# Eight-core decoder layer: the first two pool groups projected with channels on partitions, their two- and four-token means formed as shifted sums on VectorE

## The edit

Groups 0 and 1 (windows of two and four tokens) no longer have `pp` and `band` steps. Their projection (`pq`, `pq4`) has the weights as the stationary operand and 512 tokens as columns, so that channels lie on partitions at once; there are four such steps of eight products for each group and half. ScalarE copies each result in float32 to `sg_t` (group 0) or to rows of `t12_t` (group 1). VectorE forms group 0 as one difference of neighbouring tokens (`diff`), and group 1 as two additions of shifted rows and one combined multiply and add (`diff4`), after a copy of the three tokens before; these write `T2` in bfloat16. The factors 1/2 and 1/4 go into the folded pool map. The order of the pool steps and the shares dealt to the last attention rounds change with it. Groups 2 and 3 keep their steps.

```diff
@@ -172,6 +172,10 @@
         return [[("v", b, g, pr)] for pr in range(8)]
 
     def pool_units(self, b, hf, g):
+        if g == 0:
+            return [[("pq", b, hf, cc, tq), ("diff", b, hf, cc, tq)] for cc in range(2) for tq in range(2)], []
+        if g == 1:
+            return [[("pq4", b, hf, cc, tq), ("diff4", b, hf, cc, tq)] for cc in range(2) for tq in range(2)], []
         proj = [[("pp", b, hf, g, gi)] for gi in range(4)]
         band = [[("band", b, hf, g, cc, tq)] for cc in range(2) for tq in range(2)]
         return proj, band
...
@@ -220,7 +224,7 @@
         inv = [[[("rden", b, hp, q)] for q in range(4)] for hp in range(2)]
         mul = [[[("att", b, hp, q)] for q in range(4)] for hp in range(2)]
         mixed = self.pooled(pj, bd)
-        tail = [[f for u in mixed[a:z] for f in u] for a, z in ((0, 3), (3, 6), (6, 9), (9, 12), (12, 14), (14, 16))]
+        tail = [[f for u in mixed[a:z] for f in u] for a, z in ((0, 3), (3, 5), (5, 7), (7, 8), (8, 10), (10, 12))]
         for i in range(4):
             tail[2 + i].append(inv[0][i])
             if i < 3:
...
@@ -239,10 +243,8 @@
 
     def pooled(self, pj, bd):
 
-        out = [[u] for u in pj[0]]
-        for g in range(1, 4):
-            out += [[p, d] for p, d in zip(pj[g], bd[g - 1])]
-        return out
+        out = [[u] for u in pj[0]] + [[p, q] for p, q in zip(pj[2], pj[1])]
+        return out + [[p, d] for p, d in zip(pj[3], bd[2])]
 
     def attention(self, b, fills):
         values = {ph: self.v_units(b, ph // 2 + 1) for ph in (1, 3)}
...
@@ -791,6 +800,15 @@
 
     def sg(self, off, n):
         return self.part(self.sg_t[:], 2048, off, [[1, n]])
+
+    def hist(self, cc):
+        return self.cT_t[:, 4 + cc, 0:1]
+
+    def hist4(self, cc):
+        return self.part(self.cT_t[:], 16, 1 + 3 * cc, [[1, 3]])
+
+    def row4(self, n, off, w):
+        return self.part(self.t12_t[:], 2048, 640 * (n % 3) + off, [[1, w]])
 
     def ps(self, bk, off, dims, p0=0, n=P):
         return self.part(self.psum[bk][:], 512, off, dims, p0, n)
...
@@ -993,6 +1011,15 @@
                               [(m.hT[:, kk, tk:tk + 128], m.w(sl, kk, 0, 256)) for kk in range(KC)])
             ins.then_inc(m.full[t.bank], 1)
 
+        elif k in ("pq", "pq4"):
+            _, b, hf, cc, tq = s
+            sl = landed(("pi", b, hf, 1 if k == "pq4" else 0))
+            h_ready(b, 2 * hf + tq)
+            t = opened((s, 0))
+            t0 = hf * HALF + tq * 512
+            product(m.psum[t.bank][:, :], [(m.w(sl, kk, cc * 128, 128), m.hT[:, kk, t0:t0 + 512])
+                                           for kk in range(KC)]).then_inc(m.full[t.bank], 1)
+
         elif k == "band":
             _, b, hf, g, cc, tq = s
             pe.wait_ge(m.c2_landed, 32)
...
@@ -1033,7 +1060,10 @@
         elif k == "close":
             _, b, hf, mo, tt = s
             sl = landed(("fo", b, hf, mo // 2))
-            for g in range(4):
+            for cc in range(2):
+                pe.wait_ge(m.diff_ready, c.value["diff", ("diff", b, hf, cc, tt)])
+                pe.wait_ge(m.diff_ready, c.value["diff", ("diff4", b, hf, cc, tt)])
+            for g in range(2, 4):
                 for cc in range(2):
                     in_sbuf((("band", b, hf, g, cc, tt), 0))
             t = opened((s, 0))
...
@@ -1217,6 +1247,29 @@
                 act.wait_ge(m.taken[t.bank], t.taken)
                 nc.scalar.copy(m.uh_t[:, g, :], m.u_t[:, g % 2, 8, :]).then_inc(m.uh_ready, 1)
 
+        elif k == "pq":
+            _, b, hf, cc, tq = s
+            if b + hf > 0:
+                t = c.bank[last_up(b, hf), 1]
+                act.wait_ge(m.taken[t.bank], t.taken)
+            else:
+                act.wait_ge(m.pg_ready, 1)
+            t = filled((s, 0))
+            if hf == 0 and tq == 1:
+                if b > 0:
+                    act.wait_ge(m.diff_ready, c.value["diff", ("diff", b - 1, 1, cc, 0)])
+                act.wait_ge(m.cond_ready, 1)
+                nc.scalar.copy(m.hist(cc), m.psum[t.bank][:, 511:512])
+            nc.scalar.copy(m.sg(cc * 1024 + tq * 512, 512), m.psum[t.bank][:, :]).then_inc(m.taken[t.bank], 1)
+
+        elif k == "pq4":
+            _, b, hf, cc, tq = s
+            n = 2 * cc + tq
+            t = filled((s, 0))
+            if n == 3:
+                act.wait_ge(m.diff_ready, c.value["diff", ("diff4", b, hf, 0, 0)])
+            nc.scalar.copy(m.row4(n, 3, 512), m.psum[t.bank][:, :]).then_inc(m.taken[t.bank], 1)
+
         elif k == "band" and c.taker[s] == "act":
             _, b, hf, g, cc, tq = s
             t = filled((s, 0))
...
@@ -1226,6 +1279,7 @@
         elif k == "gate":
             _, b, hf, mo, tt = s
             si = 2 * tt
+            act.wait_ge(m.diff_ready, c.value["diff", ("diff4", b, hf, 1, 1)])
             if mo > 0:
                 t = c.bank[("gate", b, hf, mo - 1, tt), 2]
                 act.wait_ge(m.taken[t.bank], t.taken)
...
@@ -1429,13 +1483,63 @@
                 m.attT[:, hp, q * 512:q * 512 + 512], m.t1(hp * 4096 + q * 512, [[1, 512]]),
                 m.t1(hp * 4096 + 2048 + q * 512, [[1, 512]]), ALU.mult).then_inc(m.att_ready, 1)
 
+        elif k == "diff":
+            _, b, hf, cc, tq = s
+            in_sbuf((("pq", b, hf, cc, 0), 0))
+            in_sbuf((("pq", b, hf, cc, tq), 0))
+            u, o = cc * 1024 + tq * 512, cc * 1024 + tq * 512
+            if tq == 1:
+                nc.vector.tensor_tensor(m.t2(o, [[1, 512]]), m.sg(u - 1, 512), m.sg(u, 512),
+                                        ALU.subtract).then_inc(m.diff_ready, 1)
+            else:
+                if hf == 1:
+                    in_sbuf((("pq", b, 0, cc, 1), 0))
+                nc.vector.tensor_tensor(m.t2(o, [[1, 1]]), m.hist(cc) if hf == 1 else m.sg(u, 1), m.sg(u, 1), ALU.subtract)
+                nc.vector.tensor_tensor(m.t2(o + 1, [[1, 511]]), m.sg(u, 511), m.sg(u + 1, 511),
+                                        ALU.subtract).then_inc(m.diff_ready, 1)
+
+        elif k == "diff4":
+            _, b, hf, cc, tq = s
+            n = 2 * cc + tq
+            first = hf == 0 and tq == 0
+            in_sbuf((("pq4", b, hf, cc, tq), 0))
+            if n >= 2:
+                dve.wait_ge(m.diff_ready, c.value["diff", ("diff4", b, hf, 0, n - 2)])
+            done = c.value["shift", s] - (5 if first else 3)
+            v, total, out = nc.vector, m.ybs_f[:, n % 2, :], (2 + cc) * 1024 + tq * 512
+            if first:
+                v.memset(m.row4(n, 0, 3), 0.0).then_inc(m.shift_done, 1)
+            else:
+                dve.wait_ge(m.cond_ready, 1)
+                v.tensor_copy(m.row4(n, 0, 3), m.hist4(cc) if tq == 0 else m.row4(n - 1, 512, 3)).then_inc(m.shift_done, 1)
+            dve.wait_ge(m.shift_done, done + 1)
+            v.tensor_tensor(total, m.row4(n, 2, 512), m.row4(n, 1, 512), ALU.add).then_inc(m.shift_done, 1)
+            dve.wait_ge(m.shift_done, done + 2)
+            v.tensor_tensor(total, total, m.row4(n, 0, 512), ALU.add).then_inc(m.shift_done, 1)
+            if hf == 0 and tq == 1:
+                v.tensor_copy(m.hist4(cc), m.row4(n, 512, 3))
+            dve.wait_ge(m.shift_done, done + 3)
+            c0 = 16 if first else 0
+            ins = v.scalar_tensor_tensor(m.t2(out + c0, [[1, 512 - c0]]), m.row4(n, 3 + c0, 512 - c0), -3.0,
+                                         m.ybs_f[:, n % 2, c0:512], ALU.mult, ALU.add)
+            if first:
+                dve.wait_ge(m.c1_landed, 64)
+                lead = m.ybs_f[:, n % 2, 0:16]
+                v.tensor_tensor(lead, lead, m.row4(n, 3, 16), ALU.add).then_inc(m.shift_done, 1)
+                dve.wait_ge(m.shift_done, done + 4)
+                v.scalar_tensor_tensor(lead, lead, 4.0, m.corr_t[:, 1, :], ALU.mult, ALU.mult).then_inc(m.shift_done, 1)
+                dve.wait_ge(m.shift_done, done + 5)
+                ins = v.scalar_tensor_tensor(m.t2(out, [[1, 16]]), m.row4(n, 3, 16), -4.0, lead, ALU.mult, ALU.add)
+            ins.then_inc(m.diff_ready, 1)
+
         elif k == "foldprep":
             dve.wait_ge(m.pg_landed, 16)
             dve.wait_ge(m.c1_landed, 64)
             for ec in range(2):
                 for g in range(4):
                     ins = nc.vector.tensor_scalar(m.pool_map(ec, g, 0, 256), m.sg(ec * 1024 + g * 256, 256),
-                                                  m.prm[:, 4, 2 * g + ec:2 * g + ec + 1], None, ALU.mult)
+                                                  m.prm[:, 4, 2 * g + ec:2 * g + ec + 1],
+                                                  1.0 / POOL_W[g] if g < 2 else 1.0, ALU.mult, ALU.mult)
             ins.then_inc(m.pg_ready, 1)
 
         elif k == "pp" and c.taker[s] == "dve":
...
@@ -1443,7 +1547,7 @@
             t = filled((s, 0))
             dve.wait_ge(m.fold_landed[g % 2], 32)
             for gg in (g - 2, g + 2):
-                if 0 <= gg < 4 and (hf == 1 or gg < g):
+                if 2 <= gg < 4 and (hf == 1 or gg < g):
```

(13 more changed lines are left out.)

## The computation

```python
POOL_WINDOWS = (2, 4, 8, 16)          # four groups of 256 channels

def causal_multiscale_pool(u):        # u: (B, S, G, C)
    uf = u.astype(jnp.float32)
    cs = jnp.cumsum(uf, axis=1)
    pos = jnp.arange(S)
    outs = []
    for g, w in enumerate(POOL_WINDOWS):
        csg = cs[:, :, g]
        lagged = jnp.pad(csg, ((0, 0), (w, 0), (0, 0)))[:, :S]
        count = jnp.minimum(pos + 1, w).astype(jnp.float32)[None, :, None]
        outs.append((csg - lagged) / count)
    return jnp.stack(outs, axis=2) - uf

h = x * (1.0 + sc1) + sh1
q, k, v, pool_in, ga, gb = jnp.split(h @ w_in[l], split_at, axis=-1)
...                                   # att: dilated window attention of q, k, v
branch_a = att @ w_branch_att[l]
pm = causal_multiscale_pool(pool_in.reshape(B, S, 4, 256))
pg = jnp.einsum('bsgc,gce->bsge', pm, w_pool_group[l]).reshape(B, S, 1024) * pool_scale[l]
merged = sigmoid(ga) * branch_a + sigmoid(gb) * (pg @ w_branch_pool[l])
x = layer_norm(DEEPNORM_ALPHA * x + g1 * (merged @ w_out[l]), ...)
...                                   # then the SwiGLU feed-forward part and its layer norm
```

## The kernel as it stood

| | |
|---|---|
| median of three runs | 1944.95 us |
| the profiled execution's own time | 1946.1 us |
| its span on the slowest core | 1945.0 us |
| TensorE (PE) busy | 1866.9 us, 96% |
| VectorE (DVE) busy | 884.9 us, 45% |
| ScalarE (ACT) busy | 752.3 us, 39% |
| share of TensorE in the chain that ended last | 88% |

### Profiler output for the unedited kernel

How to read it: one execution, slowest core, us unless ns; L and a number is a source line. 1 busy time by engine, 2 the same in 40 slices (tenths; PEclk the granted TensorE clock), 3 DMA queues, 4 the chain that set the end, 5 groups by cost and what they waited for, 6 DMA issues and landing times.

```text
span 1945.0 us, 32726 instructions; the slowest of 8 cores (1940.6 to 1945.0 us)
## 1 busy us (share of the span) xinstructions
PE 1866.9 (96%) x11346; PEld 976.3 (50%) x11520; DVE 884.9 (45%) x1446; ACT 752.3 (39%) x1308; POOL 328.3 (17%) x484
## 2 busy tenths in 40 slices
PE   2999999999999999999999999999999999999996
PEld 1566854444446444444455675444444654444444
DVE  1546653551325535534266655355232563552326
ACT  1565542641015326410267544255101542641036
POOL 1243000210014002100134300020000400201020
PEclk9999999999999999999999999999999999999998
DMA  9989554565455746667562224545454576459302
GB/s 197 212 114 157 109 130 71 76 88 75 68 86 101 160 99 120 95 112 161 78 119 56 34 45 99 107 76 75 68 86 68 92 162 124 77 78 153 62 1 87
DMA packets 60254, 193.44 MB, mean 99 GB/s; under 512 B 6976, under 2 KB 9024, under 8 KB 58816
## 3 DMA queue, kind: packets, MB, share of 16 engines
q0 software_dynamic: 38016, 136.20, 45.5%
q1 hardware_dynamic: 22080, 55.14, 9.7%
HBM read 300.24 MB, written 18.87 MB: 164 GB/s over the span
## 4 chain that ended last, share of the span: by engine, by line
PE 88%; DMA 3%; issue 3%; DVE 2%; ACT 2%; SPq 1%; POOL 0%; DVEq 0%; ACTq 0%; POOLq 0%
PE ps L890 58%; PE ps L1119 15%; PE ps L913 7%; DMA wring<-w_ada 2%; PE ps L1081 2%; PE ps L1067 1%; PE ps L965 1%; DMA t_t<-xT 1%; PE ps L939 1%; DVE T L1540 1%; DVE T L1533 1%; PE ps L1092 1%; PE ps L1007 1%; SPq L1640 1%; DMA wring<-w_qk 1%
## 5 line engine op out<-in xcount | busy, mean ns | idle before, releaser
L890 PE MATMUL ps<-T,wring 128*128 128x512 bf16 x3129 | 702.6, 379 | 4.3
L890 PEld LDWEIGHTS ps<-T,wring 128*128 128x128 bf16 x3200 | 312.2, 98 | 380.2 <-issue 5.4
L1119 PE MATMUL ps<-T,wring 128*128 128x512 bf16 (+1 forms) x1446 | 311.9, 372 | 4.5 <-DVE T L1547 2.8
L1311 ACT ACTIVATE sg_t<-ps 128x512 f32<-128x512 f32 x176 | 103.5, 596 | 529.0 <-PE ps L890 523.3
L1547 DVE TENSOR_TENSOR T<-ps,sg_t 128x512 bf16<-128x512 f32 x176 | 121.0, 691 | 408.8 <-PE ps L890 362.6
L1516 DVE SCALAR_TENSOR_TENSOR T<-ps,GA,T 128x512 f32<-128x512 f32 (+1 forms) x264 | 193.7, 734 | 201.7 <-PE ps L1119 154.8
L890 PE MATMUL ps<-hT,wring 128*128 128x512 bf16 x1008 | 230.0, 379 | 0.9
L1119 PEld LDWEIGHTS ps<-T,wring 128*128 128x128 bf16 x1472 | 144.0, 99 | 165.7 <-issue 7.5
L890 PE MATMUL ps<-wring,hT 128*128 128x256 bf16 x1792 | 207.3, 273 | 0.3 <-ACT u_t L1214 0.3
L890 PEld LDWEIGHTS ps<-wring,hT 128*128 128x128 bf16 x1792 | 177.6, 106 | 18.9 <-issue 0.4
L913 PE MATMUL ps<-hT,wring 128*128 128x512 bf16 x725 | 170.0, 382 | 12.0 <-DMA wring<-w_qk 6.6
(11 more groups left out here) (124 smaller groups left out, 1587.4 us busy)
## 6 DMA issues: line engine op xcount, KB each, us to landing
wring<-w_gate POOLq DMA_DIRECT2D x40, 512.0 KB, 6.8
wring<-w_up POOLq DMA_DIRECT2D x40, 512.0 KB, 8.3
T<-xT SPq DMA_DIRECT2D x32, 512.0 KB, 15.1
wring<-w_down POOLq DMA_DIRECT2D x32, 512.0 KB, 8.8
T<-xT SPq DMA_DIRECT2D x14, 1024.0 KB, 13.2
outT<-T SPq DMA_DIRECT2D x56, 256.0 KB, 5.1
wring<-w_ada POOLq DMA_DIRECT2D x24, 512.0 KB, 10.4
wring<-w_pi POOLq DMA_DIRECT2D x16, 512.0 KB, 6.2
```

The source lines that it names most:

```text
L890: ins = nc.tensor.matmul(out, lhsT, rhs, start=(i == 0), stop=(i == len(pairs) - 1))
L1119: ins = nc.tensor.matmul(m.psum[t.bank][:, 0:w], m.w(sl, kf, (mo % 2) * 128, 128), m.act(kf, c0, w), start=(kf == 0), stop=(kf == nf - 1))
L1311: nc.scalar.activation(m.sg_t[:, c.gate_place[s], :], m.psum[t.bank][:, :], AF.Silu).then_inc(m.taken[t.bank], 1)
```

## Timing with the edit

Run time went up by 0.97%.

The kernel became slower: a median of 1963.24 us (five runs) against 1945.03 us for the kernel before (five runs, the three of before among them), a ratio of 1.0097 with a 95% interval of 1.0084 to 1.0109. In some runs of either kernel one die runs at a lower clock, and the ratios leave these out. Removing the band products should have taken about 10.5 us off, so some 28.7 us came from elsewhere (1963.24 - 1945.03 + 10.5).

The account below looks back on a forecast made before the run. TensorE was taken to bound all four pool stretches. Removed band steps gain about 10.5 us, less 2 to 3 us of new TensorE idle, giving likeliest 1937 us, range 1932 to 1945.

Parts of the forecast that it names:

- The band products are worth 10.5 us: TensorE in the four pool stretches: 32 band steps of 0.33 us go, gaining about 10.5 us.
- The projection gains nothing: TensorE's projection step: sixteen 256-column products take 1.75 us, eight of 512 columns 1.73 us, so no gain.
- VectorE has 7 us more to do in each stretch: VectorE per pool stretch: about 12 us of new passes against some 5 us of evictions that leave.
- The order leaves slack: Pool stretches: banks, late-needed exponentials and norm steps spilling into the merge absorb VectorE's delays; only 2 to 3 us lost.
- VectorE would be nearly full in the first halves: First halves: VectorE about as loaded as TensorE, one to two microseconds of new TensorE idle each; less in second halves.
- The strongest way to slower: Four-token steps: strict VectorE order exposes passes and eviction, 16 times 2.7 us, 43 us, about 1977 us; chance 0.03.

## Review

### Why the prediction was wrong

The prediction said 1937 us, a gain of about 8 us, in a range of 1932 to 1945 us; measured were 1963.24 us against 1945.03 us, a loss of 18.2 us. That this is a change within 2%, to which it gave 0.96, says nothing for its mechanism, since the forecast gain lies there too.

The main cause: the four-token step (VectorE's short copy and three passes for group 1) holds VectorE for 2.5 us and waits in order for ScalarE's eviction of its row, the copy of the projection out of PSUM, while ScalarE's evictions wait in order behind work that needs VectorE. In the second halves this ring took 4.71 us a turn where TensorE brought two projections in 3.5 us, and VectorE's queue held evictions besides. In the first halves VectorE had as much to do as TensorE, and the additions that free the attention's banks stood behind the steps. TensorE then waited 22.6 us (1.8 us before) for these additions and for evictions, and its clock fell to the lower level in three of the four stretches. With the evictions moved to ScalarE and the step placed one pool unit later, and every pass kept, the kernel took 1939.44 us against 1945.09 us.

Point by point:

- *The band products are worth 10.5 us.* Right. With the passes cut to 16 columns (most of group 1's result left out) and the step later, the ratio was 0.9942, about 11 us (7 to 15 us by its interval), and the pool stretches were within 0.8 us of what TensorE needs.
- *The projection gains nothing.* Right: 1.72 us for eight wide products, 1.75 us for sixteen narrow ones.
- *VectorE has 7 us more to do in each stretch.* Right as a mean, 25.5 us in all or 6.4 us for each, but uneven: inside the stretches it was 6.6 and 7.5 us in the first halves and 1.8 and 1.9 us in the second. Three passes of 0.69 us made a step of 2.5 us, because a pass that needs the one before started 0.79 us after it.
- *The order leaves slack: eight banks of about 1.75 us each, exponentials needed two rounds later, norm steps that spill into the merge; 2 to 3 us are lost.* This step failed: about 28.7 us were lost. In the first halves some of the banks hold scores and attention outputs, a few tenths of a microsecond of TensorE's work each, and TensorE waited 7.8 us for the additions that free them. In the second halves the band steps follow soon after the projections and need their evictions. And a bank is no slack against a ring: there the lag grew with every turn, by 3.3 us in the first (6.8 less 3.5) and by 1.2 us in each of the two that follow (4.7 less 3.5).
- *VectorE would be nearly full in the first halves, hence a loss of 1 to 2 us in each, less in the second halves.* The premise held: VectorE was busy for 39.1 and 39.5 us of the first halves, where TensorE needs 39.0 and 38.7. The loss did not follow it: 6.6 and 8.4 us in the first halves, and as much, 7.6 and 7.7 us, in the second, where VectorE was busy for 29.3 of 42.7 us. So occupancy was the wrong measure there. With 32 evictions moved off VectorE its busy time in the stretches was that of the kernel before (118.8 and 119.3 us), and the time was still 1964.64 us (1947.59 us before on that chip), a ratio of 1.0082, because TensorE's evictions now waited on ScalarE, 12.3 us, behind norm outputs that waited for VectorE.
- *The strongest way to slower: the chain of each step exposed, 43 us, 1977 us.* It named strict order, and the loss was two thirds of its size, but TensorE never waited for a shifted sum; the time reached it through the evictions queued behind. That its size comes this near is luck.

Group 1 carries the loss. Group 0 changed alone, with one pass a step, gave a ratio of 0.9969. How the 28.7 us divide between ring, queue and clock is not settled to the microsecond: the step later alone gave back about 7 us, the evictions moved alone about 3 us, which the intervals do not separate from nothing, and both together about 25 us. By the stretches of one profiled core each, the step later alone shortened mainly the second halves (6.3 of 8.1 us) and the evictions moved alone only the first. No run changed ScalarE's order alone (its evictions ahead of the norm outputs); whether that opens the ring is not shown.

### What to carry to other kernels

Before moving work to an engine that is half idle, follow the new step once round: what it waits for, what that producer waits for in its own order, and whether this leads back to the engine itself; one turn of that ring must be shorter than the time in which TensorE brings the next unit. If it is longer, place the waiting step one unit later in the order and take evictions out of the queue in which it stands. Here the lighter queue alone left a ratio of 1.0082 and the later step alone 1.0059, against 1.0097 without either; together they gave 0.9967. Free banks should only put off a lag that grows with each turn; that is argued, and no run tested it. Count slack in microseconds of TensorE's work per bank, not in banks.

### What the runs showed of the hardware

Two float32 passes of VectorE over 128x512 that depend on each other by a semaphore started 0.79 us apart (626.62, 627.41), two that do not depend 0.60 us apart (628.83, 629.43), though each is recorded with 0.69 us: a dependence cost 0.19 us here. The Trainium skill, "VectorE: DVE Perf Modes", section "The DRAIN you can't avoid", has each operation wait until the one before has left the pipe, an operation that nothing holds start earlier, and a semaphore after each of a row of copies cost nothing extra. The earlier start agrees with the 0.60 us; for passes that need each other's result the semaphore was not free here, and the measurement decides. The same page of the Trainium skill, section "The TRN2 errata — SBUF-src ops pay a fixed extra latency per instruction", gives (N + 151) / 0.96 ns for a float32 addition of two tensors, 691 ns for 512 columns; the trace's 692 ns agree.

TensorE's clock fell to its lower level, 1.2 GHz, in three of the four stretches of the profiled core, and came back within the stretch. Four of the five falls came after a wait of 2.1 to 3.2 us for an eviction, one after waits of 1.3 and 0.5 us for attention additions; the first stretch had waits of 2.3 and 2.1 us and kept its clock. The slice from 640 to 650 us had a mean granted clock of 0.83, and 16 products of 512 columns took 5.13 us there instead of 3.46 us. In the kernel before the clock was 1.00 in all slices of 10 us of the four stretches. The Trainium skill, "TensorE: Matmul & The Clock Gate", section "What's actually happening", has the clock depend on how busy TensorE has just been; that the falls came behind waits agrees with it.
